# An encoder block on eight cores: more buffers and other PSUM banks for the first slots, and tables, bias loads and weight conversions at other places

## The edit

Four x buffers instead of three, and four more for tiles 4 to 7 in the space that the first bias table takes later, so that eight loads are asked for at once. Transposes of tiles 0 to 19 go through the OB banks and v projections of chunks 0 to 2 through the SC banks, which nothing uses before the first scores. The block-ordered copies of aT (aTb) get six single buffers instead of two of four. The gain row comes as a full 128-row table, and the weights of q, k and v are asked for sooner. k and q of slots 0 to 7 are copied from PSUM in steps 1 and 2 of the slot. The rotary tables are made in the warm-up (first half) and slots 1 to 3 (second half), in the buffers that the reciprocals use later, and stored in slot 4 with four transfers; reciprocals and scale_y wait for that store. Positions come laid out by the host. The bias of the first pair is loaded by GpSimd's queue in slots 1 and 2, that of the second pair in slots 9 and 10 behind the v loads. Five conversions move to slots 4 to 8, and the dilated stage keeps 11 of 16.

```diff
+def x_buf(t):
+    return t if t < 8 else (t - 8) % 4
+def x_last(t):
+    return t - 8 if t < 12 else t - 4
...
         with ExitStack() as mix:
             aT = sb(mix, "aT", [128, 8, SEQ], BF16)
             PT = [sb(mix, f"PT{i}", [128, 2, 512], BF16) for i in range(4)]
+            with ExitStack() as pht:
+                ang = [sb(pht, f"ang{i}", [128, 512], F32) for i in range(2)]
+                rc = [sb(pht, f"rc{i}", [128, 512], F32) for i in range(2)]
             recip = [sb(mix, f"recip{i}", [128, 512], F32) for i in range(2)]
...
             with ExitStack() as phn:
+                with ExitStack() as phx:
+                    xe = [sb(phx, f"xe{i}", [128, D], F32) for i in range(4)]
                 bias0 = sb(phn, "bias0", [128, 2, 4, NA_TAB], F32)
...
-                aTb = [sb(phn, f"aTb{i}", [128, 8, 4, 128], BF16) for i in range(2)]
+                aTb = [sb(phn, f"aTb{i}", [128, 8, 128], BF16) for i in range(6)]
...
-                    xb = [sb(phf, f"xb{i}", [128, D], F32) for i in range(3)]
+                    xb = [sb(phf, f"xb{i}", [128, D], F32) for i in range(4)]
...
-                pad = sb(phn, "bias_pad", [128, 2 * 4 * NA_TAB], F32)
+                pad = sb(phn, "pad", [128, 6784], F32)
...
+                with ExitStack() as pha:
+                    posi = [sb(pha, f"posi{i}", [128, 512], I32) for i in range(2)]
+                    kf = sb(pha, "kf", [128, 512], F32)
...
-            with ExitStack() as pht:
-                skip = sb(pht, "skip_bias0", [128, 2 * 4 * NA_TAB], F32)
...
-                ki = sb(pht, "ki", [128, 512], I32)
-                cst_out = [sb(pht, f"cso{i}", [128, 512], F32) for i in range(4)]
...
-        abk = Ring("aTb", 2, at)
...
+        def t_ring(t):
+            return (OB, ob) if t < 20 else (PJ, pj)
+        def v_ring(n):
+            return (SC, sc) if n < 3 else (PJ, pj)
...
-                    i = xr.take(w, t)
-                    e.dma_start(out=xb[i][:], in_=x_d[t * 128:(t + 1) * 128, :]).then_inc(x_in[i].up(("x", t), by=16), 16)
+                    i = x_buf(t)
+                    w.wait_ge("free", "x", x_last(t))
+                    e.dma_start(out=xall[i][:], in_=x_d[t * 128:(t + 1) * 128, :]).then_inc(x_in[i].up(("x", t), by=16), 16)
...
 
             def keep_cs(half, tab):
                 w.wait_ge("cso", half, tab)
...
-                for q in range(4):
-                    src = cst_out[2 * half + tab][32 * q:32 * q + 32, :].unsqueeze(1).broadcast_to([32, 4, 512])
-                    e.dma_start(out=cs_d[2 * q + half, :, :, tab, :].rearrange("r f j -> f r j"), in_=src).then_inc(
-                        cso_out.up(("cs_kept",), by=16), 16)
+                e.dma_start(out=cs_d[half].rearrange("r q f a j -> (q f) r a j")[:, :, tab, :],
+                            in_=(rc, ang)[tab][half][:, :].unsqueeze(1).broadcast_to([128, 4, 512])).then_inc(
+                    cso_out.up(("cs_kept",), by=16), 16)
 
...
             load_norm_x(0)
+            e.dma_start(out=gmix[:], in_=gmix_d[:, :]).then_inc(gmix_in.up(("gmix",), by=16), 16)
             e.dma_start(out=identb[:], in_=identb_d[:, :]).then_inc(ident_in.up(("ident",), by=16), 16)
-            e.dma_start(out=gmix[:], in_=grows_d[0:1, :].partition_broadcast(128)).then_inc(gmix_in.up(("gmix",), by=16), 16)
-            for t in range(1, 7):
+            for t in range(1, 8):
                 load_norm_x(t)
-            e.dma_start(out=cst[:], in_=cst_d[:, :]).then_inc(const_in.up(("const",), by=16), 16)
+                if t == 2:
+                    e.dma_start(out=cst[:], in_=cst_d[:, :]).then_inc(const_in.up(("const",), by=16), 16)
+                    load_pos(0)
+            load_pos(1)
             for m in range(N_NA + NLAG + 1):
                 if 2 <= m < 10:
                     keep_v(m - 2)
-                if m == 9:
-                    load_bias(1, 0)
                 if 3 <= m < 11:
                     load_v(m - 3)
-                if m == 9:
-                    load_bias(1, 1)
                 if m == 10:
                     load_v(8)
                 if 10 <= m <= N_NA:
                     load_v(m - 1)
-                if m < 7:
+                if m in (9, 10):
+                    load_bias(1, m - 9)
+                if m < 6:
                     for j in range(4):
-                        load_norm_x(4 * (m + 1) + j + 3)
-                if m < 2:
-                    load_bias(0, m)
-                if m == 3:
+                        load_norm_x(4 * (m + 1) + j + 4)
+                if m == 4:
+                    for half in range(2):
+                        for tab in range(2):
+                            keep_cs(half, tab)
+                if m == 28:
+                    w.wait_ge("cs_kept")
                     e.dma_start(out=dmask[:], in_=dmask_d[:, :]).then_inc(dmask_in.up(("dmask",), by=16), 16)
-                if m in (10, 13):
-                    load_pos((m - 10) // 3)
                 if 10 <= m < 32 and m % 3 == 2:
                     keep_aT((m - 11) // 3)
-                if 18 <= m < 22:
-                    keep_cs((m - 18) // 2, m % 2)
...
                 i = ysr.take(w, *value)
+                w.wait_ge("cs_kept")
                 w.wait_ge("recip", *value)
...
-                dst = aTb[abk.held(n)][:, :, i, :].rearrange("p k (r c) -> p k r c", r=8)
+                dst = aTb[k][:, :, :].rearrange("p k (r c) -> p k r c", r=8)
...
-                if t == 1:
+                if t == 0:
                     e.dma_start(out=wqk[0][:], in_=wN_d[0].rearrange("p (k n) -> p k n", k=8)).then_inc(wqk_in[0].up(("wqk", 0), by=16), 16)
-                if t == 4:
+                if t == 2:
                     e.dma_start(out=wv[:], in_=wNV_d.rearrange("p (k n) -> p k n", k=8)).then_inc(wv_in.up(("wv",), by=16), 16)
...
-                if m == 2:
+                if m in (1, 2):
+                    w.wait_ge("an", 7)
+                    e.dma_start(out=bias[0][:, m - 1], in_=rpbx_d[m - 1].rearrange("p (i c) -> p i c", i=4)).then_inc(
+                        bias0_in.up(("bias", 0), by=16), 16)
+                if m == 5:
                     e.dma_start(out=wqk[1][:], in_=wN_d[1].rearrange("p (k n) -> p k n", k=8)).then_inc(wqk_in[1].up(("wqk", 1), by=16), 16)
                 if m in (8, 16):
                     w.wait_ge("proj_end", m // 8 - 1)
                     e.dma_start(out=wqk[(m // 8 + 1) % 2][:], in_=wN_d[m // 8 + 1].rearrange("p (k n) -> p k n", k=8)).then_inc(
                         wqk_in[(m // 8 + 1) % 2].up(("wqk", m // 8 + 1), by=16), 16)
+                if 4 <= m < 9:
+                    convert(m - 4)
                 if 10 <= m < 32 and m % 3 == 1:
-                    convert((m - 10) // 3)
+                    convert((m - 10) // 3 + 5)
...
                 if dc == NLAG + 1:
-                    convert(8)
-                if 8 <= dc < N_DIL and dc % 8 in (2, 3, 5):
-                    convert(9 + 3 * (dc // 8 - 1) + (2, 3, 5).index(dc % 8))
+                    convert(13)
+                if 8 <= dc < N_DIL and dc % 8 in (2, 4):
+                    convert(14 + 2 * (dc // 8 - 1) + (2, 4).index(dc % 8))
...
-                bk = banks[PJ + pj.take(w, "T", t)][:, :].bitcast(BF16)
+                first, ring = t_ring(t)
+                bk = banks[first + ring.take(w, "T", t)][:, :].bitcast(BF16)
...
-                bk = banks[PJ + pj.take(w, "V", n, i)]
+                first, ring = v_ring(n)
+                bk = banks[first + ring.take(w, "V", n, i)]
...
-                    act_done.up(("aT", t), ("free", "pj", "T", t)), 1)
+                    act_done.up(("aT", t), ("free", ring.name, "T", t)), 1)
...
                 i = rcr.take(w, *value)
+                w.wait_ge("cs_kept")
...
-                        e.activation(out=cst_out[2 * half + tab][:], in_=(rc, ang)[tab][half][:], func=AF.Sin).then_inc(
+                        e.activation(out=(rc, ang)[tab][half][:], in_=(rc, ang)[tab][half][:], func=AF.Sin).then_inc(
...
-                    if m < 8 and i == 3:
-                        q_out(m)
...
                         norm_square(4 * (m + 1) + i + 2)
+                    if m < 8 and i == 2:
+                        q_out(m)
...
-                if m == 17:
+                if m == 3:
                     tables()
...
             for t in range(5):
                 norm(t)
+                for step in range(3 * t, min(3 * t + 3, 11)):
+                    angles(0, step)
...
-                    if 12 <= m < 18:
-                        angles((m - 12) // 3, 4 * (m % 3) + i)
-                    if m < N_NA and i == (2 if m < 8 else 1):
+                    if 8 <= m < N_NA and i == 1:
                         k_out(m)
...
                         norm(4 * (m + 1) + i + 1)
                         if i % 2 == 0:
                             norm_out(4 * (m + 1) + i)
+                    if m < 8 and i == 1:
+                        k_out(m)
```

(73 more changed lines are left out.)

## The computation

```python
# x (8, 4096, 1024) f32; GRID_W = 64; one layer
a = rms_norm(h, g_mix)
qa, ka, va, qd, kd, vd, gate_na, gate_dil = jnp.split(a @ w_in, split_points, axis=-1)
# 8 heads of 64 on the 64x64 token grid, clamped window of 8 rows x 16 columns, bias by head
y_na = merge(neighborhood_attention(heads(qa, 8), heads(ka, 8), heads(va, 8), rpb))
# 12 heads in groups (window, dilation) (128,1), (512,4), (2048,16), cos and sin of positions * inv_freq
y_dil = merge(dilated_attention(rotary(heads(qd, 12), positions), rotary(heads(kd, 12), positions), heads(vd, 12)))
mixed = sigmoid(gate_na) * (y_na @ w_branch_na) + sigmoid(gate_dil) * (y_dil @ w_branch_dil)
h = h + mixed @ w_out
h = h + square(relu(rms_norm(h, g_mlp) @ w_up)) @ w_down
h = h + sigmoid(rms_norm(h, g_ple) @ w_ple_gate) * (p @ w_ple_proj)
return rms_norm(h, g_final)
```

## The kernel as it stood

| | before |
|---|---|
| median of 3 runs (lowest to highest) | 2340.84 us (2339.65 to 2375.07) |
| profiled execution, slowest core | 2340.39 us, span 2339.3 us |
| spans of the eight cores | 2293.9 to 2339.3 us |
| busy: PE, DVE, ACT, POOL | 2124.5, 1040.0, 823.6, 672.4 us |
| chain that ended last: PE, DMA, issue, DVE, ACT, POOL | 73, 8, 5, 4, 3, 3% |
| moved by DMA | 406.92 MB, mean 174 GB/s |
| granted clock of TensorE, slowest core | 0.963 |

### One profiled run, no edit

How to read it: one execution, slowest core, us unless ns; L and a number is a source line. 1 busy time by engine, 2 the same in 40 slices (tenths; PEclk the granted TensorE clock), 3 DMA queues, 4 the chain that set the end, 5 groups by cost and what they waited for, 6 DMA issues and landing times.

```text
span 2339.3 us, 36672 instructions; the slowest of 8 cores (2293.9 to 2339.3 us)
## 1 busy us (share of the span) xinstructions
PE 2124.5 (91%) x12464; PEld 1039.9 (44%) x12464; DVE 1040.0 (44%) x1480; ACT 823.6 (35%) x1352; POOL 672.4 (29%) x673
## 2 busy tenths in 40 slices
PE   4777788768988887999999999999999999999898
PEld 2333444335554553444444444444444444444343
DVE  4554867634864563423423422432432432431424
ACT  4445777414344363222322321321321331330322
POOL 4441323754466323202302401401401400400301
PEclk9988989889998998999999999999999999999999
DMA  7635998587767648744655565565574674464543
GB/s 213 194 86 140 184 225 169 120 145 167 159 146 163 135 127 280 218 172 145 190 223 163 168 242 166 154 242 143 170 250 154 144 274 154 135 239 160 147 154 99
DMA packets 155973, 406.92 MB, mean 174 GB/s; under 512 B 77072, under 2 KB 101648, under 8 KB 126992
## 3 DMA queue, kind: packets, MB, share of 16 engines
q1 hardware_dynamic: 82000, 350.55, 45.1%
q0 software_dynamic: 6208, 37.23, 11.1%
q10 hardware_dynamic: 67584, 16.79, 4.6%
HBM read 370.44 MB, written 67.11 MB: 187 GB/s over the span
## 4 chain that ended last, share of the span: by engine, by line
PE 73%; DMA 8%; issue 5%; DVE 4%; ACT 3%; POOL 3%; SPq 3%; DVEq 0%; ACTq 0%; POOLq 0%
PE bank L1097 19%; PE bank L1111 19%; PE bank L1125 5%; PE bank L1135 4%; PE bank L1058 4%; PE bank L1063 4%; DMA s_cs<-cs_keep 3%; PE bank L947 3%; PE bank L857 2%; PE bank L1071 2%; PE bank L933 2%; PE bank L867 2%; DMA y_keep<-s_yst 2%; SPq L507 2%; DVE s_bz L1429 1%
## 5 line engine op out<-in xcount | busy, mean ns | idle before, releaser
L1111 PE MATMUL bank<-s_slot,s_uT 128*128 128x512 bf16 x2048 | 443.3, 379 | 0.0
L1097 PE MATMUL bank<-s_cT,s_slot 128*128 128x512 bf16 x1792 | 387.9, 379 | 0.0
L1111 PEld LDWEIGHTS bank<-s_slot,s_uT 128*128 128x128 bf16 x2048 | 200.4, 98 | 241.6
L790 POOL TENSOR_SCALAR s_stat<-s_stat 128x1 f32<-128x1 f32 x96 | 27.7, 289 | 950.3 <-ACT s_junk L1316 947.4
L1603 DVE TENSOR_TENSOR s_uT<-s_sg 128x512 bf16<-128x512 f32 x256 | 177.2, 692 | 269.2 <-ACT s_sg L1349 269.2
L1316 ACT ACTIVATE s_junk<-s_hh 128x1024 bf16<-128x1024 f32 x96 | 101.3, 1055 | 547.4 <-DVE s_hh L1581 513.5
L1581 DVE TENSOR_TENSOR s_hh<-bank,s_hh 128x512 f32<-128x512 f32 x128 | 88.3, 690 | 417.0 <-PE bank L1111 373.6
L1097 PEld LDWEIGHTS bank<-s_cT,s_slot 128*128 128x128 bf16 x1792 | 175.3, 98 | 211.4
L1349 ACT ACTIVATE s_sg<-bank 128x512 f32<-128x512 f32 x256 | 152.8, 597 | 302.1 <-PE bank L1097 298.6
L709 POOL TENSOR_TENSOR s_AB<-s_t 128x512 bf16<-128x512 f32 x96 | 170.3, 1795 | 172.3 <-DVE s_t L1487 132.4
L933 PE MATMUL bank<-s_aT,s_wdl 128*128 128x512 bf16 x768 | 194.0, 400 | 18.1 <-DVE s_t L1487 13.4
(11 more groups left out here) (105 smaller groups left out, 2657.5 us busy)
## 6 DMA issues: line engine op xcount, KB each, us to landing
s_slot<-wSb SPq DMA_DIRECT2D x192, 1024.0 KB, 6.2
wSb<-wS POOLq DMA_DIRECT2D x24, 1024.0 KB, 13.4
s_cs<-cs_keep SPq DMA_DIRECT2D x48, 512.0 KB, 6.2
s_xb<-x SPq DMA_DIRECT2D x32, 512.0 KB, 5.1
s_hh<-x SPq DMA_DIRECT2D x8, 2048.0 KB, 16.9
out<-s_hh SPq DMA_DIRECT2D x32, 512.0 KB, 8.9
s_bias<-rpbx SPq DMA_DIRECT2D x8, 1472.0 KB, 15.9
aT_keep<-s_aT SPq DMA_DIRECT2D x8, 1024.0 KB, 8.4
```

The costliest lines, as they stand in the source:

```text
L1097: m = e.matmul(bk[:, :], lhsT=wu[:, fc % 4, kc, :], rhs=(cT if g < NG - 1 else mxT)[:, kc, :], start=(kc == 0), stop=(kc == 7))
L1111: m = e.matmul(bks[tt][:, :], lhsT=uT[:, fc, tt * 128:(tt + 1) * 128], rhs=wd[:, k, :], start=(fc == 0), stop=(fc == 31))
```

## Measured

The edit cost 2.6% of the run time.

The kernel became slower: 2402.47 us median against 2340.24 us, ratio 1.0263 with a 95% interval of 1.024 to 1.0287. The profiled execution took 2398.02 us on its slowest core, span 2396.9 us. The two medians are over four executions each; the ratios, and the times given for the experiments, leave out executions in which one die ran at a lower granted clock and took longer.

The account below looks back on a forecast made before the run. The prediction held that no one engine bounds the kernel. Gains of 10 us at the start, 15 us in slots 0 to 7 and 15 us from 200 to 350 us, together 40 us, gave 2300 us, range 2268 to 2332.

Parts of the forecast that it names:

- The dilated stage: Stage after the neighbourhood stage: five conversions fewer, yet given no gain, since its chain is made of other waits.
- The start: First loads and norms: eight x tiles asked for at once remove most of 16 us of load waits; 10 us kept.
- Slots 0 to 7: About 40 to 200 us: spare PSUM banks cut TensorE idle time of 31 to 54 us until scores start; 15 us kept.
- strongest counter-case: VectorE held at positions' load, conversions in slots 4 to 8 delaying x and v tiles: 10 us lost, 2350 us.
- The stretch from 200 to 350 us: Neighbourhood stage: bias load behind the v loads and table steps gone from there; 15 us kept.
- the early terms: Gains ahead of the dilated stage: 10 us at the start, 15 us in slots 0 to 7, 15 us from 200 to 350 us.

## Review

### Why the prediction was wrong

The main cause of the slowdown, from 2340.24 to 2402.47 us, is the new order of the cos and sin table in HBM. A load of one tile, 128 rows of 4 KB, was one block before; after the change it is 4 pieces of 32 rows which can't be merged, and the transfer occupies a quarter of the DMA engines: from 400 to 860 us exactly four packets were under way at 42.5% of the moments, where it was 1.3% before, and the DMA share was 0.25 in a stretch where these loads were nearly all that ran. VectorE waited 119.8 us for these loads instead of 41.5 us, and the rotary products of the dilated stage took 476.2 us instead of 408.6 us. With nothing else altered but each load asked for as four transfers of 32 rows, the changed kernel came back to 0.9962 (0.9905 to 1.0019) of the kernel before, and the wait to 29.9 us. With pieces one row of 4 KB apart put into the kernel before, and nothing else, it rose to 1.0401 (1.0344 to 1.0457), with a wait of 137.2 us. So it is the shape of the transfer, not the distance in HBM, and no other part of the change, that made the kernel slower.

The Trainium skill, "DMA: Bandwidth & Descriptors", section "Why a DMA increments its semaphore by 16 and not by 1", states the rule: the number of engines is the largest one up to 16 that divides the slowest dimension (of a size other than 1) of both access patterns. For 4 pieces on one side and 128 partitions on the other it gives 4. The trace agrees, with the share of 0.25 and the four packets at a time.

Point by point:

- The dilated stage was given nothing: "since its chain is made of other waits". This is the step that failed, with 67.6 us. The loads of cos and sin were 12.4% of the chain from 480 to 960 us before, so a change to their transfer lay on the path; after it they were 48.4%. The prediction names only the five conversions taken out of the stage, and does not speak of the new order of the table. Nor were those conversions worth nothing: with each load of cos and sin in four transfers, putting them back there lengthened the stretch by 12.8 us (402.5 to 415.3).
- The start was to give 10 us, for eight loads of x asked for at once. The first projection came no sooner (the first matmul of q and k at 28.8 us, before 25.9; of v at 39.1 us, before 39.0): one wait of 19.93 us took the place of the rounds. What was won lay in slots 0 to 3: the first scores came at 80.0 us instead of 90.8 us. Those are the slots where the idle PSUM banks were used; no run tried the banks alone.
- Slots 0 to 7 were to give 15 us out of "31 to 54 us" of TensorE's idle time. From 40 to 200 us that idle time was 34.7 us before (125.3 us busy of 160); the prediction read its range off two slices, of 13.22 and 16.09 us, where the others reach up to 18.53 us of 20. The 10.8 us up to the first scores were halved in slots 4 to 8: the last matmul of the v projections began at 193.2 us instead of 198.6 us, 5.4 us earlier. TensorE had 5.91 us of work from 120 to 140 us (14.03 us before), at a granted clock of 0.52 of full speed, behind a wait of 23.14 us for an x tile. In that place stand 4 MB of table stores, issued ahead of the x loads on the same queue, and the moved conversions. With each load of cos and sin in four transfers, leaving out three quarters of the stores lifted TensorE's busy time from 100 to 140 us from 18.21 to 26.95 us, and putting the conversions back lifted it to 25.90 us. The prediction's strongest counter-case had named the conversions' part of this, not the stores'; the other half of that case, VectorE held at the load of the positions, cost 2.9 us of its time.
- The stretch from 200 to 350 us was to give 15 us, for the bias load behind the v loads and the tables gone. In size this term came out nearly right. From the last v projection to the last q and k projection the kernel took 186.9 us instead of 199.2 us, 12.3 us less (by the medians of the eight cores 9.8 us less). The gain lies from 250 to 300 us; VectorE had the table steps from 233 to 281 us before. There were 438 weight loads of TensorE instead of 333 on the slowest cores, and 428 to 438 instead of 329 to 361 over all. That the tables are the reason is argued; no run moved them alone. The wait for v tiles stayed, 21.12 us instead of 14.58 us, and from 200 to 250 us nothing was won (321 weight loads instead of 329). With each load of cos and sin in four transfers and the conversions back at their old places this wait was gone from the chain, and 407 matmuls ran there where 314 did with the conversions early. So the conversions moved to slots 4 to 8 had a part in holding these loads up. Whether the bias load, now behind the v loads of the same slot, would have been enough without them was not tried apart.
- Together the last q and k projection came 17.7 us earlier (5.4 and 12.3 us), and the rotary products 15.2 us earlier, not 40 us. So the sum of the early terms was more than twice too large as well, apart from the step that failed. With the loads in four transfers the whole change is worth 0.4%, in an interval that includes no gain at all; with only one of the four identical copies of the tables stored as well, the ratio is 0.9894 (0.9841 to 0.9947), about 1%.

### What to carry to other kernels

When a change reorders a buffer in HBM, look at every transfer that reads it: if its outer dimension can no longer be merged, the same bytes may go over a few DMA engines. Here 4 pieces instead of 128 rows lengthened the stretch of 48 loads by 67.6 us; four transfers, each with 32 rows outermost, removed that. A transfer already in the chain of a later stage makes an early change dangerous: go through the diff by what later stages load, not only by where the edits stand. Work that is moved into a gap of the DMA queues is not free there either: the waits for x and v tiles grew, and half of the 10.8 us won up to the first scores was gone when the v projections ended.

### What the runs showed of the hardware

A gap of 4 KB between 4 pieces of 128 KB was enough to slow a load of 512 KB so that the kernel lost 4% (1.0401). Such a load had four packets under way at a time; with each load in four transfers of 32 rows, 12 or more packets were under way at 55% of the moments from 400 to 860 us, against 33% in the changed kernel. In the profile's list of DMA issues the slow loads show no time to landing, where the same loads showed 6.2 us before. Before, after, and in four transfers:

```profile
s_cs<-cs_keep SPq DMA_DIRECT2D x48, 512.0 KB, 6.2
```

```profile
s_cs<-cs_keep SPq DMA_DIRECT2D x48, 512.0 KB
```

```profile
s_cs<-cs_keep SPq DMA_DIRECT2D x192, 128.0 KB, 3.6
```

The changed kernel's chain has 14 waits for them between 370 and 900 us, of 14.46 to 27.21 us from issue to landing; before there were four, of 8.87 to 19.71 us. The 144 further issues of the four transfers are not free: they stand in the chain from 460 to 900 us with 6.0% (SPq L515), which did not outweigh the gain.

```profile
by line: PE bank L974 16.1%; issue 13.2%; PE bank L960 8.8%; SPq L528 6.1%; SPq L515 6.0%; DMA y_keep<-s_yst 5.1%; PE bank L1012 4.3%; DVE s_t L1517 4.0%; PE bank L1036 3.9%; POOL s_yst L687 3.9%; PE bank L990 3.8%; DMA s_slot<-wSb 3.6%; AC
```
